# Exponentials of the attention scores written back into PSUM

## What was changed

The exponentials overwrite the scores in their PSUM banks, and the multiply reads them there. The two SBUF buffers `Pf` and their waits are gone. The banks are given back at `prob` instead of at `sexp`, for the prompt's score units and for the sample's.

```diff
-        self.size = {"scr": 6, "row": 4, "Pf": 2}
+        self.size = {"scr": 6, "row": 4}
...
-        self.lend("Pf", ("Pf", t, j, 0), "prob", t, j, 0, i=j % 2)
         self.marks("smax sexp srec prob", t, j, 0)
-        self.give(("sc", t, j), self.at["sexp", t, j, 0], True)
+        self.give(("sc", t, j), self.at["prob", t, j, 0], True)
...
-            self.lend("Pf", ("Pf", t, 4, g), "prob", t, 4, g, i=0)
             self.marks("smax sexp srec prob", t, 4, g)
-            self.give(("ss", g), self.at["sexp", t, 4, g], True)
+            self.give(("ss", g), self.at["prob", t, 4, g], True)
...
-        Pf = [T("Pf%d" % i, [128, D], F32) for i in range(2)]
...
-                        p4 = Pf[j % 2][r0:r1, :].rearrange("p (h m) -> p h m", h=4)
                         o4 = row[i][r0:r1, :].rearrange("p (h m) -> p h m", h=4)
-                        e.tensor_tensor(out=o4, in0=p4, in1=rdn[r0:r1, j, :].unsqueeze(2).to_broadcast([r1 - r0, 4, 256]),
+                        e.tensor_tensor(out=o4, in0=pv, in1=rdn[r0:r1, j, :].unsqueeze(2).to_broadcast([r1 - r0, 4, 256]),
                                         op=ALU.mult).then_inc(sem["prob"], 1)
...
-                        pi, pfree = lent(("Pf", t, j, g))
                         act.wait_ge(*at("smax", t, j, g))
-                        for f in pfree:
-                            act.wait_ge(*f)
                         for h in range(4):
-                            i = e.activation(out=Pf[pi][r0:r1, h * 256:(h + 1) * 256], in_=pv[:, h, :], func=AF.Exp,
+                            i = e.activation(out=pv[:, h, :], in_=pv[:, h, :], func=AF.Exp,
                                              bias=nmx[r0:r1, j, h:h + 1], scale=1.0, accum_out=den[r0:r1, j, h:h + 1])
                         i.then_inc(sem["sexp"], 1)
```

## What the kernel has to compute

```python
q = (x @ w_q).reshape(bsz, s, N_MEM_HEADS, MEM_HEAD_DIM)          # 4 heads of 256
sc = jnp.einsum('bshd,bmhd->bhsm', q, mem_k).astype(jnp.float32) * (MEM_HEAD_DIM ** -0.5)
p = jax.nn.softmax(sc, axis=-1).astype(x.dtype)
o = jnp.einsum('bhsm,bmhd->bshd', p, mem_v).reshape(bsz, s, D_MODEL)
x = _layernorm(ALPHA * x + o @ w_mem_o, ln_mem_g, ln_mem_b)
...
f = (jax.nn.silu(x @ w_gate) * (x @ w_up)) @ w_down
```

## The kernel as it stood

| what | value |
|---|---|
| time, median of 3 runs | 3367.35 us (3366.23 to 3393.15) |
| profiled execution, span of the slowest core | 3372.6 us |
| TensorE busy | 3251.8 us, 96% |
| VectorE busy | 1902.1 us, 56% |
| ScalarE busy | 879.4 us, 26% |
| mean granted TensorE clock, core 1 | 0.987 |
| chain that ended last | PE 86%, DMA 8%, DVE 2%, ACT 1% |

### Profiler output for the unedited kernel

The page is one execution under the profiler, slowest core; times in us unless marked ns, Lnnn a source line. Parts: engine busy times, 40 slices in busy tenths (PEclk is TensorE's granted clock), DMA queues, the critical chain, the costliest instruction groups (busy, mean ns, idle before and its releaser), DMA issues.

```text
span 3372.6 us, 48417 instructions; the slowest of 8 cores (3341.7 to 3372.6 us)
## 1 busy us (share of the span) xinstructions
PE 3251.8 (96%) x16808; PEld 1530.3 (45%) x16808; DVE 1902.1 (56%) x3430; ACT 879.4 (26%) x1687; POOL 339.3 (10%) x357
## 2 busy tenths in 40 slices
PE   6889989999989899899999999999999999999998
PEld 3534444444444444444444444444444444444443
DVE  4544654646556466554565646556564655656453
ACT  1422212222221222322213222231222323122220
POOL 1111111001010010000100101010010101000000
PEclk9899999999999999999999999999999999999999
DMA  9999898587676845545254464545446454644543
GB/s 175 201 200 199 183 253 193 161 214 203 209 157 201 179 151 202 163 153 191 102 212 155 156 200 156 192 147 214 153 156 203 153 195 148 215 148 156 192 146 119
DMA packets 95453, 599.35 MB, mean 178 GB/s; under 512 B 10960, under 2 KB 13136, under 8 KB 35376
## 3 DMA queue, kind: packets, MB, share of 16 engines
q1 hardware_dynamic: 81696, 505.07, 43.6%
q0 software_dynamic: 12096, 87.17, 16.3%
q10 hardware_dynamic: 1424, 4.02, 0.5%
HBM read 616.38 MB, written 71.18 MB: 204 GB/s over the span
## 4 chain that ended last, share of the span: by engine, by line
PE 86%; DMA 8%; DVE 2%; issue 1%; POOL 1%; ACT 1%; DVEq 0%; SPq 0%; POOLq 0%; ACTq 0%
PE bank L1044 33%; PE bank L1065 17%; PE bank L938 12%; PE bank L981 11%; PE bank L1024 6%; PE bank L920 3%; DMA ringB<-wsc 2%; PE bank L993 1%; DMA ringB<-wpk 1%; DMA wsc<-ringB 1%; DMA mem_k_prompt<-scr 1%; DMA ringA<-wpk 1%; DMA xbuf<-x_prompt 1%; PE bank L1005 1%; POOL rs L1605 1%
## 5 line engine op out<-in xcount | busy, mean ns | idle before, releaser
L1044 PE MATMUL bank<-feat,ringB 128*128 128x512 bf16 x5632 | 1258.3, 380 | 12.6 <-DMA ringB<-wpk 3.8
L1044 PEld LDWEIGHTS bank<-feat,ringB 128*128 128x128 bf16 x5632 | 550.8, 98 | 679.1 <-issue 27.3
L1065 PE MATMUL bank<-ringB,hT 128*128 128x512 bf16 x2696 | 614.1, 381 | 20.7 <-DMA ringB<-wsc 19.2
L1348 DVE TENSOR_TENSOR hT<-bank,scr 128x512 bf16<-128x512 f32 x352 | 238.3, 690 | 542.3 <-PE bank L1044 335.3
L981 PE MATMUL bank<-ringA,F 128*128 128x512 bf16 x1984 | 453.2, 382 | 21.7 <-DMA ringA<-wpk 12.6
L938 PE MATMUL bank<-feat,ringA 128*128 128x512 bf16 x1984 | 451.6, 379 | 0.0
L1474 ACT ACTIVATE row<-xbuf 128x1024 bf16<-128x1024 f32 x128 | 135.3, 1057 | 1064.2 <-DVE xbuf L1320 1064.2
L1065 PEld LDWEIGHTS bank<-ringB,hT 128*128 128x128 bf16 x2696 | 259.7, 98 | 330.7 <-issue 33.8
L1605 POOL TENSOR_TENSOR rs<-ve,mhalf 128x1 f32<-128x1 f32 (+1 forms) x130 | 186.1, 1431 | 1736.4 <-DVE ve L1311 1736.4
L981 PEld LDWEIGHTS bank<-ringA,F 128*128 128x128 bf16 x1984 | 191.9, 98 | 245.4 <-issue 29.5
L1510 ACT ACTIVATE scr<-bank 128x512 f32<-128x512 f32 x352 | 203.2, 594 | 367.6 <-PE bank L1044 366.5
(11 more groups left out here) (142 smaller groups left out, 2178.0 us busy)
## 6 DMA issues: line engine op xcount, KB each, us to landing
ringB<-wsc SPq DMA_DIRECT2D x205, 1024.0 KB, 6.4
ringA<-wsc SPq DMA_DIRECT2D x103, 1024.0 KB, 7.0
ringA<-fsc SPq DMA_DIRECT2D x62, 1024.0 KB, 12.8
ringB<-wpk POOLq DMA_DIRECT2D x36, 1024.0 KB, 16.4
y_prompt<-xbuf SPq DMA_DIRECT2D x64, 512.0 KB, 3.1
xbuf<-x_prompt SPq DMA_DIRECT2D x60, 512.0 KB, 10.2
ringB<-wsc SPq DMA_DIRECT2D x25, 768.0 KB, 10.7
ringA<-wpk POOLq DMA_DIRECT2D x18, 1024.0 KB, 22.0
```

The costliest lines, as they stand in the source:

```text
L1044: i = e.matmul(b[:, :], lhsT=w[:, o:o + 128], rhs=FF[:, kc, :], start=kc == 0, stop=kc == 7)
L1065: i = e.matmul(b[0:rows(j), :], lhsT=h_of(j)[:, kf, :], rhs=w[:, o:o + 512], start=kf == 0, stop=kf == NKF - 1)
L1348: e.tensor_tensor(out=hT[:, f, :], in0=bank(("gu", t, f, 1)), in1=sg[:, 0:512], op=ALU.mult).then_inc(sem["h"], 1)
```

## Timing with the edit

The kernel now needs 1.2% more time.

The changed kernel is slower: the ratio to the kernel before is 1.0121, 95% interval 1.0094 to 1.0148, over 20 executions of each. On 3367.35 us that is 3408 us (3399 to 3417). Some executions of every program here ran with a lower granted clock on one die; the ratios leave these out. The profiled execution took 3397.58 us, its slowest core 3396.0 us.

A forecast was written before the change was run, and what follows sets the result against it. The prediction took TensorE, busy 96% of the span, as the bound: 2.65 us a tile over 15 tiles is 40 us, less a few for the sample tiles, so 3367 + 38 = 3405 us, range 3392 to 3416.

The forecast's parts named there:

- The step that the second and the fourth score unit of a tile would be late, and the third not: TensorE's score matmuls: all four units share banks 4 and 5; second starts 2.0 us later, fourth 0.65, third undelayed.
- The size of the second unit's delay: Second score unit of a tile: waits for the first unit's multiply, ending at 2397.58, and starts 2.0 us later.
- The fourth unit's 0.65 us: Fourth score unit: started at 2412.99, but the multiply before it ends at 2413.48, so it moves to about 2413.6.
- The term of 2.65 us a tile: Attention part of each tile: delays of the second and fourth score units, 40 us over 15 tiles.
- a few us off for them: Sample tiles: more work stands between the score units, so a few us come off the 40 us.
- The strongest way to the other side: Stalls fall together with waits for weights, or the ring gets ahead; most is given back, ending at 3372 us.
- That the multiply would cost the same: VectorE's normalising multiply: reading PSUM costs the same as SBUF, judged by the maximum's 1224 ns against 1225 ns.
- the 0.2 us allowed for it: ScalarE's exponentials writing PSUM: no row shows the cost; 0.2 us either way allowed for a set of four.
- the sum said 38 us: Whole kernel: 40 us over 15 tiles, less a few us for the sample tiles, added to 3367 us.

## Afterwards

### Why the prediction was right, and which terms were off

**The cause.** The main cause of the 1.2% is the later release of the scores' two PSUM banks, not the work in PSUM. A score unit is the 16 matmuls of one subtile's scores, and the planner gives all four score units of a tile the same pair, so TensorE's next score matmuls wait for the normalising multiply and no longer for the exponentials only. With the release of the prompt's four score units made late and the exponentials left in SBUF, the kernel took 1.0094 times the time before (1.0072 to 1.0116), 32 us more; the changed kernel took 1.0121 times (1.0094 to 1.0148), 41 us more. Outside the steady tiles (those without waits for weights) TensorE waited 4.6 us for the exponentials before; after the change it waited 37.5 us for the multiply in all. With all this work in PSUM, but the units ordered so that no score unit of a steady tile waited for the multiply, a steady tile took 197.0 us, as it did with the exponentials in SBUF and nearly the same order.

**Which units wait.** The step that the second and the fourth score unit of a tile would be late, and the third not, was right: their distances from the unit before grew by 1.63, 0 and 0.59 us in a steady tile, for the second, third and fourth. The transposes that fall between two units make the other pair the younger one, which is why least recently freed still means the same pair each time. With the transposes of the fourth subtile moved ahead of the first unit, that unit took the other pair and the second unit's wait was gone. The Trainium skill, in Perfetto Trace Analysis under Matmuls, asks that independent matmul groups rotate through different PSUM banks, so that one is read out while the next is computed. The trace agrees: where the same pair came round, TensorE idled 1.70 us at the second unit.

**The size of the second unit's delay.** The prediction said 2.0 us; it measured 1.63 in 12 of the 15 tiles. The step that failed is the reading of one tile as all tiles: it was the one place where the reciprocal began 0.45 us after the last exponential's sum was read. At the other 65 sets of exponentials of the trace it began after 0.10 us. In the kernel before, the reciprocal in that place on core 1 (the read ended at 2395.54):
```profile
2396.00 0.18 DVE L1332 RECIPROCAL rdn<-den 128x4 f32<-128x4 f32 x1 [3.81 <-ACT Pf L1500]
```
and the read and the reciprocal in a usual tile, on core 7:
```profile
1986.66 0.21 ACT L1500 ACTIVATION_READ_ACCUMULATOR Pf<-bank,nmx 128x1 f32 x1
1986.98 0.18 DVE L1332 RECIPROCAL rdn<-den 128x4 f32<-128x4 f32 x1 [3.46 <-ACT Pf L1500]
```
The odd tile did lose 1.98 us, so the mechanism was right and the sample was odd. The fourth unit's 0.65 us measured 0.59. The term of 2.65 us a tile was therefore 2.2, and over 15 tiles 33 us, not 40.

**The tiles around the sample.** The prediction took a few us off for them, the sample group's frames being worked along with two tiles. In the tile where the down projection carries the sample as well, neither unit was late: 25 matmuls instead of 20 and the sample's hT stand between the first two units, 10.4 us from start to start, more than the 10.08 that the late release asks. But the sample's own tile lost 2.0 us at its second and fourth unit and waited 0.7 and 1.6 us more for multiplies elsewhere, as the sample's score units release late too. These two almost cancel.

**What was given back.** The strongest way to the other side was that stalls fall together with waits for weights. Some of this happened. The delays add up to about 35 us (31 at the score units of the 15 tiles, 1.7 in the first one, where TensorE's wait at the transposes grew from 1.4 to 3.1 us, and 2.3 more of waits in the sample's tile), while the span, with the time at half clock counted at half, grew by 26 us in the median of the cores (18 to 44 by core), from 3325 to 3351 us. On core 7 the waits for weights between 700 and 1300 us fell from 14.5 to 7.8 us, probably since the ring of weight buffers had got ahead during the stalls. From the ninth tile on nothing was given back.

**What the exponentials and the multiply cost in PSUM.** That the multiply would cost the same was right: its median is 1225 ns with either source. The mean exponential fell from 472 to 445 ns, but they still start 0.45 us apart, and a set of four takes 1.93 us either way: the 0.2 us allowed for it was 0. What did change is that ScalarE begins 0.05 us sooner after the maximum, here at the load of its table ahead of the first set of a tile, on core 7 before and after:
```profile
1982.29 1.23 DVE L1330 TENSOR_REDUCE nmx<-bank 128x4 f32<-128x1024 f32 x1 [2.69 <-PE bank L1024]
1983.65 1.28 ACT L1500 ACT_TABLE_LOAD   x1 [5.90 <-DVE nmx L1330]
...
1993.09 1.23 DVE L1327 TENSOR_REDUCE nmx<-bank 128x4 f32<-128x1024 f32 x1 [2.69 <-PE bank L1021]
1994.39 1.28 ACT L1493 ACT_TABLE_LOAD   x1 [5.84 <-DVE nmx L1327]
```
The load writes no exponential, so this points to the dropped waits for the two buffers; no run took them away alone. The Trainium skill, Perfetto Trace Analysis under Optimizing Scalar/DVE Operations, gives an access overhead of about 93 ns on SBUF and 51 ns on PSUM for ScalarE, and of 60 and 125 ns for VectorE. It adds that these are engine-busy times and that a profiled duration holds about twice as much. The direction agrees for ScalarE, with 27 ns where an estimate from these figures of the Trainium skill is 42, or 84 in a profiled duration; for VectorE no such difference shows in this multiply, and here the measurement decides.

**The sum.** 3405 us was predicted, within the measured 3399 to 3417. Part of that is luck: the sum said 38 us, with a tile's term too large and nothing given back, the traces of one execution of each kernel bear 26 us, and the ratio of the executions lies at 41 with an interval from 32 to 50. What makes up the rest between the traces and the executions no run shows.

### What to carry to other kernels

Before a buffer is saved by working in place in PSUM, ask which event then frees the banks, who takes them next in the planner's order, and how much other work stands between; the cost is roughly the chain (6.2 us here from the start of the maximum to the end of the multiply in a tile's first unit, 1.28 of it a table load of ScalarE) less that work, at every use. A rotation by least recently freed does not rotate if small users regularly land in the other pair. And read the length of a chain in several tiles before multiplying it by their number.

### What the runs showed that I had not expected

- VectorE's reciprocal starts 0.10 us after the last exponential's sum is read in 65 of 66 cases and 0.45 us after it in one, in the same tile on all eight cores and in both kernels. The runs do not say why.
- Moving eight transposes ahead of a score unit cost 0.67 us a tile, since the unit then took banks whose last content was still being read.
- In the changed kernel, in that same tile, four of eight cores had the granted clock at half (1.2 GHz) for 3.4 us just as the second unit's matmuls began, behind an idle stretch of 2.06 us; the 1.70 us of the other tiles from the ninth on had no such drop. By stretches on core 7 (us, PE busy, granted clock, DMA share, GB/s):
```profile
2393.60:2397.00 3.40, 1.42 (x7) 1.00 0.94 207
2397.00:2400.40 3.40, 3.33 (x9) 0.53 0.02 2
2400.40:2403.80 3.40, 3.40 (x17) 0.97 0.00 0
```
It cost these cores about 1.7 us (the tile took 200.7 us against 199.0 on the others). With unit 0 alone released late and the exponentials in SBUF, all eight cores had a drop as long there, beginning 0.5 to 1.3 us after the unit's start; with all four units late no core had it, after a wait as long (2.10 us in both). So the idle stretch by itself does not decide it, and what does was not tried.
